# Even and odd heads alternate in the score products and in the stick-breaking output

### Which function is being tuned?

```python
# stick-breaking
z = jnp.einsum('bthd,bshd->bhts', q[:, start:end], k[:, :end]) * scale
log_keep = jnp.where(strict, jax.nn.log_sigmoid(-z), 0.0)
after = lax.cumsum(log_keep, axis=3, reverse=True) - log_keep
A = jnp.where(strict, jnp.exp(jax.nn.log_sigmoid(z) + after), 0.0)
outs.append(jnp.einsum('bhts,bshd->bthd', A, v[:, :end]))
...
# sparse attention: indexer scores, then logits of the selected keys
isc = jnp.einsum('bthd,bsd->bths', iqb.astype(F32), ik)
...
logits = jnp.einsum('bthd,btkd->bthk', qb.astype(F32), k_sel) * (SA_DH ** -0.5)
```

### What does the change do?

Score products are issued in the order of the heads (even, odd, even, odd, ...), except in the indexer's first tile, which keeps its order. In the stick-breaking output the three products of two heads, an even and an odd one, are issued in turn in place of head after head.

```diff
                 n = P * (tile + 1)
-                for k, i in sorted((head_place(i, len(heads)), i) for i in heads):
+                placed = [(head_place(i, len(heads)), i) for i in heads]
+                for k, i in sorted(placed) if one_bank else placed:
                     r = head_rows(i)
...
-                    for n in range(SB_H):
-                        o = bank(4, SEQ, (n // 2) * SEQ)[head_rows(n)]
-                        v = [zs(3, t)[:, n * DH:(n + 1) * DH] for t in range(NT)]
-                        TE.matmul(o[:, 0:P], v[0], wk(K1 + head_place(n, 8) * P, P), start=True, stop=True)
-                        at1 = (QT if n < 4 else KT) + head_place(n, 4) * SEQ
-                        TE.matmul(o[:, P:SEQ], v[0], wk(at1, P), start=True, stop=False)
-                        last = TE.matmul(o[:, P:SEQ], v[1], wk(at1 + P, P), start=False, stop=True)
+                    for pair in range(SB_H // 2):
+                        two = []
+                        for n in (2 * pair, 2 * pair + 1):
+                            at1 = (QT if n < 4 else KT) + head_place(n, 4) * SEQ
+                            two.append((bank(4, SEQ, pair * SEQ)[head_rows(n)],
+                                        [zs(3, t)[:, n * DH:(n + 1) * DH] for t in range(NT)],
+                                        wk(K1 + head_place(n, 8) * P, P), at1))
+                        for o, v, w0, at1 in two:
+                            TE.matmul(o[:, 0:P], v[0], w0, start=True, stop=True)
+                        for o, v, w0, at1 in two:
+                            TE.matmul(o[:, P:SEQ], v[0], wk(at1, P), start=True, stop=False)
+                        for o, v, w0, at1 in two:
+                            last = TE.matmul(o[:, P:SEQ], v[1], wk(at1 + P, P), start=False, stop=True)
```

### What did one profiled run look like?

One profiled execution on the slowest core, in us unless ns is written; L12 is line 12 of the kernel. 1 busy time (PEld: TensorE's weight loads), 2 busy tenths in 40 slices (PEclk: granted clock), 3 DMA queues, 4 the chain that ended last, 5 costly groups with the idle time before them and its releaser, 6 DMA issues.

```text
span 1638.9 us, 20095 instructions
## 1 busy us (share of the span) xinstructions
PE 1615.3 (99%) x7727; PEld 1327.3 (81%) x7727; DVE 1284.1 (78%) x1520; ACT 1007.3 (61%) x1307; POOL 38.8 (2%) x70
## 2 busy tenths in 40 slices
PE   9999999999999999999999999999999999999996
PEld 8887888888888787888788888787888878888775
DVE  5786887555556786887698998989898898898984
ACT  5655434544455656434577777777777777777774
POOL 3100000000000100000000000000000000000000
PEclk9999999999999999999799999999999999999999
DMA  8434435665555344445699999999999999999980
GB/s 284 152 129 154 155 129 188 194 195 181 190 187 179 132 145 149 144 145 190 226 365 351 363 352 335 350 333 362 352 335 351 328 364 345 339 354 330 353 291 26
DMA packets 291188, 410.78 MB, mean 251 GB/s; under 512 B 15842, under 2 KB 221460, under 8 KB 291092
## 3 DMA queue, kind: packets, MB, share of 16 engines
q1 hardware_dynamic: 289440, 407.69, 73.5%
q10 hardware_dynamic: 1652, 1.80, 0.3%
HBM read 408.38 MB, written 1.05 MB: 250 GB/s over the span
## 4 chain that ended last, share of the span: by engine, by line
PE 95%; DVE 3%; issue 1%; ACT 0%; DMA 0%; POOL 0%; ACTq 0%; POOLq 0%; DVEq 0%
PE ps L1378 28%; PE ps L1380 28%; PE ps L1379 27%; PE ps L1600 2%; PE ps L1771 1%; PE ps L1777 1%; PE ps L1473 1%; PE ps L1758 1%; PE ps L1435 1%; PE ps L1757 1%; DVE wlo L863 1%; PE ps L1483 1%; DVE arena L1128 0%; PE ps L1578 0%; DVE arena L1123 0%
## 5 line engine op out<-in xcount | busy, mean ns | idle before, releaser
L863 DVE TENSOR_TENSOR wlo<-arena,whi 128x1024 fp32r<-128x1024 f32 x774 | 911.7, 1221 | 152.9 <-ACT whi L517 137.6
L517 ACT ACTIVATE whi<-arena 128x1024 fp32r<-128x1024 f32 x774 | 773.5, 1052 | 156.7 <-PE ps L1380 148.8
L1378 PE MATMUL ps<-whi,ahi 128*128 128x512 f32 (+1 forms) x2040 | 818.9, 401 | 1.0 <-issue 1.0
L1380 PE MATMUL ps<-wlo,ahi 128*128 128x512 f32 (+1 forms) x2040 | 796.6, 390 | 0.0
L1379 PE MATMUL ps<-whi,alo 128*128 128x512 f32 (+1 forms) x2040 | 795.1, 390 | 0.0
L1378 PEld LDWEIGHTS ps<-whi,ahi 128*128 128x128 f32 x2040 | 383.9, 188 | 82.6 <-issue 6.9
L1380 PEld LDWEIGHTS ps<-wlo,ahi 128*128 128x128 f32 x2040 | 383.3, 188 | 81.4
L1379 PEld LDWEIGHTS ps<-whi,alo 128*128 128x128 f32 x2040 | 384.4, 188 | 77.6 <-issue 4.1
L863 DVE TENSOR_TENSOR alo<-ps,ahi 128x256 fp32r<-128x256 f32 (+3 forms) x135 | 69.9, 521 | 54.8 <-ACT ahi L517 40.2
L647 ACT ACTIVATE ahi<-ps 128x256 fp32r<-128x256 f32 x88 | 33.8, 384 | 101.7 <-PE ps L1777 101.7
L517 ACT ACTIVATE ahi<-ps 128x512 fp32r<-128x512 f32 (+2 forms) x47 | 28.2, 609 | 68.5 <-PE ps L1698 29.5
(11 more groups left out here) (206 smaller groups left out, 840.8 us busy)
## 6 DMA issues: line engine op xcount, KB each, us to landing
arena<-in_moe_wg SPq DMA_DIRECT2D x176, 512.0 KB, 5.2
arena<-in_moe_wu SPq DMA_DIRECT2D x176, 512.0 KB, 6.8
arena<-in_moe_wd SPq DMA_DIRECT2D x176, 512.0 KB, 6.1
arena<-in_w_in SPq DMA_DIRECT2D x112, 512.0 KB, 4.5
arena<-in_w_branch SPq DMA_DIRECT2D x24, 512.0 KB, 4.2
arena<-in_dense_wg SPq DMA_DIRECT2D x22, 512.0 KB, 4.0
arena<-in_dense_wu SPq DMA_DIRECT2D x22, 512.0 KB, 5.0
arena<-in_dense_wd SPq DMA_DIRECT2D x22, 512.0 KB, 4.2
```

Of the source, the lines that this page charges most:

```text
L517: return nc.scalar.activation(dst, src, ACT.Copy)
L863: return V.tensor_tensor(dst, src, hi.bitcast(f32), ALU.subtract)
L1378: TE.matmul(o, ahi[:, sa], whi[:, sw], start=start, stop=False)
L1380: return TE.matmul(o, ahi[:, sa], wlo[:, sw], start=False, stop=stop)
```

### What were the times without the change?

| | |
|---|---|
| time, median of 3 runs | 1638.92 us (1637.47 to 1639.09) |
| time of the profiled execution | 1640.61 us |
| its span | 1638.9 us |
| TensorE busy | 1615.3 us (99%) |
| VectorE busy | 1284.1 us (78%) |
| ScalarE busy | 1007.3 us (61%) |
| TensorE on the chain that ended last | 95% |
| L1473, score products | 160 records |
| L1535, L1537, L1538, stick-breaking output | 32 records each |

### What was predicted before the run?

The prediction took TensorE to bound the kernel where the change acts. Savings of 0.5 + 0.5 + 0.3 = 1.3 us per layer, 2.6 us in two, against 1638.92 gave 1636.3 us, range 1633.8 to 1638.4.

### Did it help?

New time over old: 0.9984, so close to no change.

The changed kernel takes 1636.64 us (median of 17 runs, 1634.80 to 1638.41) beside 1639.30 us for the kernel before on the same chips (17 runs, 1637.39 to 1641.05): 2.66 us less. The ratio is 0.9984, 95% interval 0.9976 to 0.9991. The profiled execution has a span of 1635.4 us beside 1638.9; TensorE is busy 1611.3 us beside 1615.3.

The account below looks back on a forecast made before the run.

Parts of the forecast that it names:

- Bursts lie on the chain, so shortening them shortens the end.: Score bursts, 1.64 and 2.51 us, lie unbroken on the last-ending chain; shortening them shortens the end if weight conversions keep up.
- They already overlap in part.: Eight-head burst before the change: two products alone start about 0.11 us apart, the middle six at about half that.
- Four-head bursts have nothing left.: Four-head score bursts with 256 columns already go in pairs, four records in 0.60 us; no gain left.
- the rough range of 0.4 to 0.65: Eight-head logits: 1.55 us should near 0.86 plus some 0.1 us start-up, saving 0.4 to 0.65 us.
- smaller output term: Stick-breaking output products: perfect pairs of the two column halves save about 0.3 us per layer.
- larger score terms: Eight-head logits and stick-breaking's first score bursts: 0.5 us saved by each per layer.
- The way to the other side: Engine already pairs; 0.02 us per switch on 240 records costs 4.8 us, ending at 1641.1 us; chance of slower 0.04.
- the forecast's sum: Savings per layer of 0.5 + 0.5 + 0.3 = 1.3 us; 2.6 us in two layers.

### Why was the prediction right, and where it was off?

- **Main cause.** Even heads use rows 0 to 63 and odd heads rows 64 to 127, and the two halves work side by side: with strict alternation sixteen records take 1.09 us, where eight of one half alone take 1.10. In the old order, all even heads ahead of all odd ones, the eight-head bursts kept one half alone at their start and end. The eight-head logits went from 1.64 to 1.09 us, the two score bursts that stick-breaking issues together from 2.51 to 1.96, each stick-breaking output burst, where the two halves are columns (form 128*64 in place of 64*128), from 3.04 to 2.77 us: 1.37 us per layer, 2.74 us in two. Between the first mixer step and the last recurrence products the trace holds 2.88 us less, and the measured time fell by 2.66 us, from 1639.30 to 1636.64 (forecast: 2.6 us less, 1636.3 us). That the two differences lie within 0.1 us is in part luck, as the interval of the measured ratio, 0.9976 to 0.9991, spans about 1.5 to 3.9 us; the bursts are the firmer evidence. With the score products alone alternating, the kernel took 1637.52 us beside 1639.58.
- **"Bursts lie on the chain, so shortening them shortens the end."** Right: the lead of the mixers was still there at the end of the trace. No other engine took it back: 2.88 us at the end of the mixers, 3.44 at the end of the two profiled executions.
- **"They already overlap in part."** Right. With a wait that keeps the halves apart the old order took 1653.21 us, 13.6 us more.
- **"Four-head bursts have nothing left."** Right: 1.07 us before, 1.06 after. They issue four records of one half ahead of the other, and in the kernel before the fifth started 0.01 us after the first (54.95 and 54.96).
- **Sizes.** The eight-head bursts were given 0.5 us each and gave 0.55; the rough range of 0.4 to 0.65 held it. What the old order cost is how late the odd half began: its first record started 0.55 us after the even half's (106.82 and about 107.37), four lone records of 0.11 us and the pause of one slot behind the first of them. With three heads of each half in a row it began 0.33 us late and the burst took 1.42 us. The output was given 0.3 us a burst and gave 0.27; its second half had begun 0.28 us late in the old order. With the smaller output term and the larger score terms the sum comes to 2.74 us in place of 2.6; the last 0.14 us up to the trace's 2.88 were not taken apart, except that a four-head burst gained about 0.01.
- **The way to the other side,** 0.02 us for each switch between halves, the author's estimate, did not come: strict alternation, with the most switches, has the shortest burst, 1.09 us, the length of one half alone (1.10). From the last full product to the first half one the trace shows a step of 0.32 us (105.59 to 105.91) beside 0.23 between full products (105.82 to 106.05 in the kernel before); what makes this step longer, no run shows. The change leaves the number of such steps as it was.
- **Too coarse:** the forecast's sum had no term for the stretch near 780 us in which the granted clock is 0.50. In the profiled executions it lasted about 20 us in the kernel before and about 17 us in the changed one, and across it the difference grew by about 0.5 us; that its length is the cause is not shown.
- **What stays open.** In the score products the two halves also write to different PSUM banks, and no run separates the halves from the banks there. In the output both heads of a pair write to one bank, and their records run side by side as well (first starts at 84.54 and 84.55).

### What carries over to other kernels?

Where products use half of the array, look in the trace for the count of records under way at single instants: the eight-head burst here was at its shortest, 1.09 us, when it lasted as long as one half alone, 1.10. Beside strict alternation, groups of four records of one half (two fp32 products) cost 0.01 us in a four-head burst and 0.10 in an eight-head one, a group of six 0.33 and groups of eight 0.55. Price such a change by the bursts, not by the time: 0.55 us in a burst is plain, while 2.7 us in 1639 are less than single executions of one kernel scatter (1634.8 to 1638.4).

### What did the runs show of the hardware?

- A record started ahead of records issued earlier when it used the other half of the array. In the old order of the stick-breaking output, where each head issues six records before the next one, a record that was the seventh issued started at 84.88 us, beside the third (84.87) and ahead of the fourth (84.98): the starts are not in order of issue here.
- In the four bursts that follow, the first record of the second half began within 0.02 us of the record four before it in order of issue. Over rows: with two even heads (four records) ahead of the odd ones the first odd record starts beside the first even one (106.17 and 106.19), with three (six records) beside the third (108.28 and 108.29), with four (eight records, the old order) beside the fifth (107.37 and 107.38). Over columns, in the old order of the output, the seventh starts beside the third. What sets the distance, no run shows.
- A half that starts afresh pauses after its first record. In the changed kernel's logits two records start at 105.91 and the next two about 0.2 us later, then pairs follow at about 0.11 us: about 0.1 us of pause. In the output burst it is about 0.05: 0.16 us from the first start to the next (84.54 to 84.70), then 0.11. The pause is not special to halves: the first full product behind the burst of the kernel before is followed after 0.34 us (108.46 to 108.80), the next ones after about 0.23.
